# Column sums of the modulation product: a matmul with a column of ones in place of transpose and reduce

### What is the reference?

```python
c_act = jax.nn.silu(c)                       # c: (1, 1024)
for l in range(2):
    mod = c_act @ ada_w[l] + ada_b[l]        # ada_w[l]: (1024, 9 * 1024)
    sh1, sc1, g1, sh2, sc2, g2, sh3, sc3, g3 = jnp.split(mod, 9, axis=-1)
    h = modulate(x, norm_g[l, 0], sh1, sc1)
    x = x + 0.5 * g1[:, None] * swiglu(h, ff_w13[l, 0], ff_w2[l, 0])
    ...                                      # sh2, sc2, g2: attention; sh3, sc3, g3: second swiglu
```

### What was edited?

The four transposes of a group become four matmuls whose stationary operand is the same 128x128 block of `acc` and whose moving operand is one column of ones (fp32), so that each gives the sums of a block as one column of PSUM. VectorE's reduction of 128x512 and the addition of the bias become one addition of 128x4 that reads PSUM. The groups, their places in the streams and the waits between engines stay.

```diff
@@ class Pe, ada_sums
         b = self.take(("ada", g))
         self.wait_ge("dve", ("acc", g))
         for i in range(4):
-            t = self.tr(b[:, i * P:(i + 1) * P], self.acc[:, g % 2, i * P:(i + 1) * P])
+            t = self.mm(b[:, i:i + 1], self.acc[:, g % 2, i * P:(i + 1) * P], N.ones[:, 0:1], True, True)
         t.then_inc(*self.up(("ada", g)))
@@ class Dve, ada_sums
         self.wait_ge("mm", ("ada", g))
-        cols = N.mod[:, l, m]
-        turned = self.ps(("ada", g)).rearrange("p (a b) -> p a b", a=4)
-        self.e.tensor_reduce(out=cols, in_=turned, axis=AX, op=ALU.add).then_inc(*self.up(("free", ("ada", g))))
-        self.wait_ge("dve", self.here())
-        self.tt(cols, cols, N.V("ada_b", l)[:, m], ALU.add)
+        self.tt(N.mod[:, l, m], self.ps(("ada", g))[:, 0:4], N.V("ada_b", l)[:, m], ALU.add, ("free", ("ada", g)))
```

### What did one profiled run look like?

One profiled execution on the slowest core, in us unless ns is written; L12 is line 12 of the kernel. 1 busy time (PEld: TensorE's weight loads), 2 busy tenths in 40 slices (PEclk: granted clock), 3 DMA queues, 4 the chain that ended last, 5 costly groups with the idle time before them and its releaser, 6 DMA issues.

```text
span 3325.3 us, 49087 instructions
## 1 busy us (share of the span) xinstructions
PE 3193.8 (96%) x21062; PEld 2917.2 (88%) x21062; DVE 2279.1 (69%) x2586; ACT 1699.2 (51%) x1905; POOL 85.2 (3%) x164
## 2 busy tenths in 40 slices
PE   6999899999999999999989999999999999999999
PEld 5999799999878998799978888888888888889999
DVE  6786668788545554354574888888888888544575
ACT  4434343433523444343443777777777777444453
POOL 1010001011000000000000000000000000000000
PEclk9999899999978998899987999999999999899999
DMA  7685458688312653135411989889889889323353
GB/s 273 240 316 192 152 190 303 223 298 290 129 57 70 222 197 115 58 133 179 164 64 52 354 339 367 341 340 364 341 339 365 340 340 367 142 102 119 110 191 115
DMA packets 112350, 739.31 MB, mean 222 GB/s; under 512 B 12500, under 2 KB 12500, under 8 KB 32128
## 3 DMA queue, kind: packets, MB, share of 16 engines
q1 hardware_dynamic: 89424, 651.21, 52.4%
q0 software_dynamic: 22704, 84.91, 7.3%
HBM read 735.02 MB, written 1.05 MB: 221 GB/s over the span
## 4 chain that ended last, share of the span: by engine, by line
PE 82%; DVE 4%; ACT 2%; issue 1%; DMA 0%; DVEq 0%; ACTq 0%; POOLq 0%
PE ps L513 61%; PE ps L512 18%; PE ps L522 2%; DVE AF L2671 1%; DVE wlo L2689 1%; ACT whi L1823 1%; DVE hl L2662 0%; DVE T L2662 0%; DVE gf L2674 0%; ACT hh L1811 0%; DVE att L2680 0%; DVE X L2662 0%; ACT T L1811 0%; ACT L1811 0%; DMA AF<-in_mem 0%
## 5 line engine op out<-in xcount | busy, mean ns | idle before, releaser
L2689 DVE TENSOR_TENSOR wlo<-ring,whi 128x2048 fp32r<-128x2048 f32 x620 | 1418.9, 2291 | 472.7 <-ACT whi L1823 472.3
L1823 ACT ACTIVATE whi<-ring 128x2048 fp32r<-128x2048 f32 x620 | 1185.6, 1914 | 341.2 <-issue 230.5
L513 PE MATMUL ps<-whi,AR 128*128 128x512 f32 (+1 forms) x2724 | 877.9, 397 | 0.0
L513 PE MATMUL ps<-hh,whi 128*128 128x256 f32 x2464 | 709.8, 288 | 3.1 <-DVE wlo L2689 2.8
L513 PE MATMUL ps<-hl,whi 128*128 128x256 f32 x2464 | 704.1, 286 | 0.0
L513 PE MATMUL ps<-hh,wlo 128*128 128x256 f32 x2464 | 703.8, 286 | 0.0
L513 PEld LDWEIGHTS ps<-whi,AR 128*128 128x128 f32 x2724 | 513.3, 189 | 113.6 <-DVE AF L2662 0.4
L513 PE MATMUL ps<-wlo,AR 128*128 128x512 f32 (+1 forms) x1362 | 536.3, 394 | 0.0
L513 PEld LDWEIGHTS ps<-hh,whi 128*128 128x128 f32 x2464 | 479.0, 194 | 5.1 <-DVE wlo L2689 3.0
L513 PEld LDWEIGHTS ps<-hl,whi 128*128 128x128 f32 x2464 | 478.6, 194 | 0.2
L513 PEld LDWEIGHTS ps<-hh,wlo 128*128 128x128 f32 x2464 | 478.3, 194 | 0.3
(11 more groups left out here) (205 smaller groups left out, 3333.0 us busy)
## 6 DMA issues: line engine op xcount, KB each, us to landing
ring<-in_w SPq DMA_DIRECT2D x620, 1024.0 KB, 4.9
rring<-in_r POOLq DMA_DIRECT2D x151, 512.0 KB, 4.9
AF<-in_mem POOLq DMA_DIRECT2D x2, 1024.0 KB, 5.9
X<-in_x POOLq DMA_DIRECT2D x1, 1024.0 KB, 12.9
AF<-in_cst POOLq DMA_DIRECT2D x1, 1024.0 KB, 5.3
y_out<-X SPq DMA_DIRECT2D x1, 1024.0 KB, 3.9
cst<-in_cst POOLq DMA_DIRECT2D x1, 606.5 KB, 4.5
sm<-in_small POOLq DMA_DIRECT2D x1, 378.0 KB, 4.8
```

The source lines that it names most:

```text
L513: return self.e.matmul(out, l, r, start=start, stop=stop)
L1823: self.e.activation(N.whi[:, c % HB, :], N.ring[:, c % RING, :], ACT.Copy).then_inc(N.sem["hi"], 1)
L2689: self.e.tensor_tensor(N.wlo[:, c % HB, :], N.ring[:, c % RING, :], N.whi[:, c % HB, :].bitcast(F32), ALU.subtract).then_inc(N.sem["lo"], 1)
```

### How long did it take before?

| what | before |
|---|---|
| time, median of 3 runs | 3320.78 us (3320.64 to 3327.1) |
| profiled execution: time, span | 3327.1 us, 3325.3 us |
| TensorE busy in the span | 3193.8 us, 96% |
| VectorE busy in the span | 2279.1 us, 69% |
| ScalarE busy in the span | 1699.2 us, 51% |
| mean granted TensorE clock | 0.954 of full speed |
| within a feed-forward layer, 448 to 620 us: TensorE, VectorE busy | 172.00 and 139.00 of 172.00 us, clock 1.00 |
| opening stage, 40 to 82 us: TensorE, VectorE busy | 31.91 and 33.48 of 42.00 us, clock 0.89 |
| transposes of `acc` | 4 in each of 36 groups, median 0.27 us each, overlapping |

### What did the forecast say?

The prediction took TensorE to bound the feed-forward layers, which hold 30 of 36 groups. It added 14.4 us there and 0.7 in the hybrid layer, less 1.6 in the opening, to 3320.8: 3334.3 us, between 3326 and 3339.

### What happened to the run time?

Run time went up by 0.51%.

The changed kernel takes 3338.21 us (median of 4 runs, 3331.97 to 3343.07), the kernel before beside it 3321.76 us: a ratio of 1.0051 with a 95% interval of 1.0032 to 1.0069, 16.45 us slower. The 11 runs of it on record lie between 3331.97 and 3347.01 us, with a median of 3340.91 us. The profiled execution spans 3339.9 us.

The account below looks back on a forecast made before the run.

Parts of the forecast that it names:

- TensorE sets the pace in the feed-forward layers: Feed-forward layers, 448 to 620 us: TensorE busy for all 172.00 us, VectorE for 139.00, the chain of waits unbroken through TensorE.
- The price of a group: Feed-forward layers: four matmuls hold TensorE 0.97 us against 0.49 for transposes, 0.48 us more per group, 14.4 us for 30.
- VectorE's saving buys nothing in those layers: Feed-forward layers: VectorE loses a 0.69 us reduction per group, some 25 us in all, but has slack, so no gain.
- The opening stage gives something back: Opening stage, before the first norm: VectorE's reductions lie on the path, so dropping them takes 1.6 us off.
- The hybrid layer: Two groups in the hybrid layer add at most 1.0 us, likely about 0.7, since attention there also waits for others.
- The sum: Whole kernel: 14.4 + 0.7 - 1.6 = 13.5 us more, giving 3334.3 us, 0.4% slower.
- The rival of the prediction: TensorE's price is nil, only the opening stage's gain is left, about 3319 us; no own chance, faster got 0.05.

### Why was the prediction right, and where its terms were off?

The cause of the loss is the second pass of the fp32 product on a TensorE that has no slack. Each pass is one record with its own load of the 128x128 block. Four transposes hold TensorE for 0.40 us from start to next start; the four matmuls with a column of ones that replace them appear as eight records and eight loads, hold it for 0.91 us, and make a feed-forward step of 17.70 us one of 18.20 us. With one pass per block (fp32r operands in these layers) the four records hold it for 0.47 us and the step takes 17.76 us. Thirty groups at 0.50 us are 15.0 us, and the kernel became 16.45 us slower (3338.21 against 3321.76 us).

- **TensorE sets the pace in the feed-forward layers.** Right: TensorE was busy for 172.00 of 172.00 us there before and after, and with VectorE's part of the change alone the step stayed at 17.70 us.
- **The price of a group.** Forecast as 0.97 - 0.49 = 0.48 us, read from the row sums of squares that the kernel already had in the same form; measured 0.50 us. In the chain of waits, from which the 0.49 came, the new group takes 0.98 us; by starts it is 0.91 against 0.40 us. Thirty of them were put at 14.4 us and came to 15.0.
- **VectorE's saving buys nothing in those layers.** Right: VectorE's busy time fell by 24.7 us over the whole kernel (2279.1 to 2254.4 us), yet with its part of the change alone no feed-forward step became shorter.
- **The opening stage gives something back.** Right in kind, too small in size: forecast 1.6 us, measured 2.6 us, as the start of the first norm moved from 81.05 to 78.49 us. Counted from the first group's sums it is 3.1 us there, and 2.3 us in the run with the opening and hybrid groups changed alone. The last two reductions gave 1.5 us; the rest was won earlier in the stage, 0.7 us of it at the first group, where VectorE goes on to other work 0.26 us after the start of the sums (42.29 to 42.55) in place of 0.99 us (41.78 to 42.77).
- **The hybrid layer.** Forecast 0.7 us, at most 1.0, as twice the price at full clock; measured about 0.5 us net, by another way. The second group costs 0.96 us, since it runs at the lower clock level (from the wait ahead of it to the next projection 4.82 us in place of 3.86). The first stands ahead of a wait of TensorE for VectorE, which itself has less to do: 13.70 us in place of 14.12 to the end of that wait. That the sizes agree is luck.
- **The sum.** 15.0 + 0.5 - 2.6 = 12.9 us by the measured terms, where 13.5 were forecast. At equal granted clock the changed kernel stands 14.0 us above the kernel before (standard error about 0.7; from a straight line through span and mean granted clock of 66 runs of five kernels), so the terms close to 1.1 us, about 1.5 standard errors.
- **What the forecast left out.** The granted clock. Its mean was 0.9555 in 11 runs of the changed kernel and 0.9566 in 25 of the kernel before; at 2.9 us for each 0.001 that is about 3 us, which is the order of what lies between 14.0 and 16.45. It is not the matmuls' doing in any way that the runs show: with VectorE's part alone, TensorE's instructions as before, the mean was 0.9551. Nor do the other two kernels that ran beside it come up to 0.9566: 0.9539 with one pass per block, and 0.9549 with only the opening and hybrid groups changed. Whether a shift of the stages by some microseconds systematically leads to more time at the lower level, or whether the samples differ by chance, stays open. That the time fell inside the forecast range is in part luck: 3338.21 us, the median of 4 runs, lies 0.8 us below its upper end of 3339, and the median of all 11 runs on record, 3340.91 us, lies above it.
- **The rival of the prediction**, that the two records pass as fast as one transpose, would have given about 3319 us. The pass is what costs: 0.91 us for eight records and 0.47 us for four are 0.114 and 0.118 us for each, whether one column moves or two.

The Trainium skill, page "TensorE: Matmul & The Clock Gate", section "LDWEIGHTS (loading the stationary operand)", puts a weight load at P / 1.2 ns for P columns, and says that it is the columns of the block that matter. By that 128 columns are an estimated 107 ns, four loads 0.43 us and eight 0.85 us; the trace agrees within a tenth, with 0.91 us for eight and 0.47 us for four, and 0.40 us for the four loads of the transposes. The Trainium skill, page "FP8 and Floating Point Precision", section "TensorE Precision Notes", counts four passes through the array for a true fp32 product. Here, with one column moving, a product appears as two records and takes 1.9 times the one-pass time (0.91 against 0.47 us), not four times; for this form the measurement decides. With wide operands the trace comes nearer to four: in the convolution of the kernel before, 20 fp32 records of some 240 columns take 4.18 us at full clock, 0.21 us each, and two of them are 3.5 times the 0.12 us of a one-pass record of 256 columns.

### What carries over to other kernels?

A sum over the partitions by a matmul with one column of ones is not nearly free because one column moves: the 128x128 block still has to be loaded, once for each record, and a true fp32 product is two records here, eight loads in 0.91 us for four products. Before work is moved from a second engine to the one that bounds a stage, price it by the same operation where the kernel already has it, by the distance between starts and not by durations, and multiply by the places where that engine has no gap. Work taken off an engine with slack pays only in the stages where that engine is waited for, here the opening and, by some tenths of a microsecond, the hybrid layer. A price on TensorE also depends on its clock: the same eight records hold it for 0.91 us at the upper level and for 1.67 us at the lower.

### What did the runs show that was not expected?

The granted clock moves the whole time by more than many changes do. The 25 runs of the unchanged kernel lie between 3314.8 us (clock 0.960) and 3334.05 us (clock 0.953). In the trace such a loss can be placed: with VectorE's part alone, TensorE ran the stretch from 64 to 72 us of the opening at 0.79 of the clock, with starts of 256-column matmuls 0.21 us apart instead of 0.12, after a stretch in which it had been busy for 5.70 of 8.00 us; the kernel before, busy for 5.24 of 8.00 us ahead of the same place, kept the full clock there. What made the clock fall in one and not in the other stays open. A stage's length in a single profile is read with its clock beside it for the same reason: behind the groups of the hybrid layer, where TensorE's instructions are the same in all kernels, one part took from 41.25 us (clock 0.93) to 45.66 us (clock 0.82).
